# Attention two heads at a time, its softmax in steps of its own, and the order of transfers, weight splits and a carry flag

## The chip, the cores and the metric

The kernel runs on the 8 cores of one Trainium2 chip. Each core works on its own inputs and does not talk to the others. The time is that of the slowest core, in microseconds (us) on the device, and the median of the runs is what counts: 746.95 us for the kernel before, from 3 runs between 746.82 and 747.58 us.

## What is computed

One layer of a hybrid decoder for a prompt of 2048 positions and for 8 samples of 8 positions, in float32. Cut to what matters:

```python
h = rmsnorm(x); z = h @ w_in                 # columns shared out: qa ka va ga | xb gb | qc f ic gc
# A: 6 heads of 64, three strided windows (128,1), (512,4), (2048,16), merged by their softmax denominators
o_a = combine_by_denominator([branch(qa, ka, va, w, r) for w, r in DILATED]) * silu(ga)
# B: width-4 causal convolution, gates, linear recurrence h[t] = a[t] * h[t-1] + u[t]
o_b = rg_lru(causal_conv(xb)) * silu(gb)
# C: gated linear recurrence with a 128 x 64 state per head
o_c = hgrn2(silu(qc), f, ic) * silu(gc)
y = rmsnorm(x + concat(o_a, o_b, o_c) @ w_out)
```

The three windows become one softmax per query: a mask holds the logarithm of how many windows contain a key. Each core owns 256 prompt positions and one sample. It recomputes what it needs of the 1792 positions ahead of its own (`PRE`), padded with zeros, so all cores do the same amount of work.

## The kernel before, in words

**Products.** `w_in` is cut into 36 tiles of 128 columns. A float32 product is made of three matmuls of rounded float32 parts (`mm3`, L1389 to L1391). `plan()` writes out 148 products ("events", `P i`), each of 8 x 3 matmuls: 256 moving columns for most kinds, 384 for `v` and `ic`. They come in this order: events 0 to 40 are the keys and values of the seven earlier groups of 256 positions and of the own group (first pass); 41 to 58 (from `pO`) are queries, gates and `qc` of the own group; 59 to 99 (from `p2`) are `xb` and `ic` of all groups (second pass), five events to a group; 100 to 147 (from `p3`) are `f` (third pass). Everything else is a step hung behind an event in the list `post[i]`. Every engine walks through the same list of steps and does its part of each, so the list sets the order of every queue: TensorE's, VectorE's, ScalarE's, POOL's, and that of SP, which issues all transfers in order and stands still where one of them must wait.

**Attention.** It runs in the second pass, beside the products, in 12 blocks: one head and 128 queries each, against 768 near keys (`knear`) and, for each 32 queries, 2 x 80 far keys (`kfar`). `a1`: scores into the two PSUM banks of `SC` (L1531 near, L1534 far; contraction over the head's 64 rows), then VectorE's scale and mask into `a_s` (L1309) and the row maximum (L1311). `ax`: ScalarE's exponential with row sums (L984). `a4`: TensorE turns eight 128-column pieces of `a_s` into the banks `G` (L1543), ScalarE and VectorE copy them to `a_pt` (L990, L1315, L1316). `a6`: weights times values into `O` (L1553 near, L1557 far), with the probabilities as the stationary side and 64 value columns as the moving side; VectorE multiplies by the reciprocal sum (L1321, L1323). After the last block `a8` turns the result (L1563) and multiplies it onto the gate (L1329). Values come from HBM once per head (`load_v`, 512 KB in two transfers).

**Around it.** `s0` to `s5` are the sample's attention, between events 33 and 57: keys and values of the cache come in pieces through two buffers (`s_kv`), and the next piece is issued by SP at the step `s1` or `s5` that frees a buffer (L674, L584). `L` loads a group's rounded activations (2 MB, L569 and L570) for the second and third pass; `load_x` loads 128 positions of `x` in the first (L558); `D` stores a group's rounded activations (L645, L646); `out` of a value event stores it (L653). `W i` splits weight tile i in a rounded part (ScalarE, L870) and a rest (VectorE L1100, POOL L769). `l2`, `lx`, `l5`, `l6` and `lq` are the recurrence of B; `l5` first multiplies the first decay with a flag (L1288), since a core's first real group starts from zero, and on the own group works the sample's start value in (L1290, L1291), then scans (L1293). `f4` and `f6` belong to C in the third pass (L1166, L1476).

Of the kernel before, what the change touches and what calls it, by code (L numbers as in the profile page):

```python
# [25 lines left out]
KD = D // P  # L26
# [22 lines left out]
NBLK = NH * QT  # L49

# [38 lines left out]
def plan():  # L89
# [87 lines left out]
    post, E = defaultdict(list), len(ev)  # L177
# [125 lines left out]
def build(nc):  # L303
# [44 lines left out]
    v_st, v_new = [sb(f"v_st{r}", [P, AW]) for r in range(2)], sb("v_new", [NT, AW])  # L348
# [13 lines left out]
    for k, (name, bufs) in enumerate((("l_xc", l_xc), ("l_r", l_r), ("l_i", l_i), ("l_sq", l_sq))):  # L362
        bufs.append(nc.alloc_sbuf_tensor_at(f"{name}3", [P, NO], F32, offset=x_at + (16 * AW if k < 2 else 3 * 4 * KD * XW) + 4 * NO * (k % 2)))
    a_vf, a_vn, a_mask = sb("a_vf", [FC, CLS, HD]), sb("a_vn", [P, NEAR // P, HD]), sb("a_mask", [P, QT, SW])
    a_s, a_pt, a_o = sb("a_s", [P, SW]), sb("a_pt", [P, 8, P]), [sb(f"a_o{q}", [P, AW]) for q in range(QT)]
# [73 lines left out]
    for s in steps:  # L439
# [11 lines left out]
        elif s[0] == "a4":  # L451
            use(s + (0,), "a_t0", s[1] + 1)
            use(s + (1,), "a_t1", s[1] + 1)
# [20 lines left out]
    back = lambda g: NG - 1 - g  # L474
    n_xb, n_k, n_f = len(by_kind("xb")), len(by_kind("k")), len(f_events)
# [53 lines left out]
    def _(sp):  # L529
        dma = sp.dma_start  # L530

        def load_w(i):
# [39 lines left out]
        def load_v(h):  # L572

            c = slice(h * HD, (h + 1) * HD)
            if h == 0:
# [15 lines left out]
        for s in steps:  # L591
# [46 lines left out]
            elif k == "X3":  # L638
# [54 lines left out]
            elif k == "a6" and s[1] % 2 == 1 and s[1] + 1 < NBLK:  # L693
                load_v(s[1] // 2 + 1)
            elif k == "vi":

                sp.wait_ge(S["h_lo"], len(xs))
# [116 lines left out]
    def _(act):  # L814
        A = nc.scalar.activation
        for s in steps:
# [164 lines left out]
            elif k == "ax":  # L981
                b = s[1]
                act.wait_ge(S["a_max"], b + 1)
                A(a_s[:], a_s[:], ACT.Exp, bias=a_nm[:, b:b + 1], accum_out=a_l[:, b:b + 1]).then_inc(S["a_p"], 1)  # L984
            elif k == "a4":
                b = s[1]
                act.wait_ge(S["g_done"], g_use[s + (0,)] + 1)
                if b:
                    act.wait_ge(S["o_done"], o_nth[("a6", b - 1)])
                A(a_pt[:, 0:4, :].rearrange("p j q -> p (j q)"), bank(s + (0,))[:], ACT.Copy).then_inc(S["a_t0"], 1)  # L990
# [22 lines left out]
            elif k == "mx":  # L1013

                c = s[1]
                if c == 0:
                    act.wait_ge(S["z_done"], own_f[NH - 1]["i"] + 1)
                    act.wait_ge(S["a_mix"], QT)
# [20 lines left out]
    def _(dve):  # L1039
# [5 lines left out]
        for s in steps:  # L1045
# [199 lines left out]
            elif k == "l2":  # L1245
# [5 lines left out]
                if u >= LB:  # L1251
                    dve.wait_ge(S["l_ix"], u - LB + 1)
                if own:
# [27 lines left out]
            elif k == "l5":  # L1281
# [6 lines left out]
                link(TT(r_[:, 0:1], r_[:, 0:1], pc(PFLAG, g), ALU.mult))  # L1288
                if own:
                    link(STT(out=i_[:, OWN:OWN + 1], in0=r_[:, OWN:OWN + 1], scalar=pc(PH0, c), in1=i_[:, OWN:OWN + 1], op0=ALU.mult, op1=ALU.add))  # L1290
                    link(V.memset(r_[:, OWN:OWN + 1], 0.0))  # L1291
                first = 0.0 if g == 0 else l_last[:, c:c + 1]
                link(V.tensor_tensor_scan(l_h[:, 0:n], r_[:, 0:n], i_[:, 0:n], first, ALU.mult, ALU.add))  # L1293
                if own:
                    V.tensor_copy(small[:, c, 6:7], l_h[:, OWN - 1:OWN])
                    V.tensor_copy(small[:, c, 7:8], l_h[:, NO - 1:NO])
                    dve.wait_ge(S["gated"], 15)
                    TT(mix[:, 3 + c, :], mix[:, 3 + c, :], l_h[:], ALU.mult).then_inc(S["l_scan"], 1)
                else:
                    V.tensor_copy(l_last[:, c:c + 1], l_h[:, OWN - 1:OWN]).then_inc(S["l_scan"], 1)  # L1300
            elif k == "a1":

                b = s[1]
                dve.wait_ge(S["a_scored"], b + 1)
                if b == 0:
                    dve.wait_ge(S["am_in"], 16)
                else:
                    dve.wait_ge(S["g_done"], g_use[("a4", b - 1, 1)] + 1)
                STT(out=a_s[:], in0=SC[:, 0:SW], scalar=SCALE, in1=a_mask[:, b % QT, :], op0=ALU.mult, op1=ALU.add).then_inc(S["a_ev"], 1)  # L1309
                dve.wait_ge(S["a_ev"], b + 1)  # L1310
                V.reduce_max(a_nm[:, b:b + 1], a_s[:], AX, negate=True).then_inc(S["a_max"], 1)  # L1311
            elif k == "a4":
                b, g = s[1], bank(s + (1,))
                dve.wait_ge(S["g_done"], g_use[s + (1,)] + 1)
                V.tensor_copy(a_pt[:, 4:6, :].rearrange("p j q -> p (j q)"), g[:, 0:2 * P])  # L1315
                V.tensor_copy(a_pt[:FC, 6:8, :].rearrange("p j q -> p (j q)"), g[:FC, 2 * P:4 * P]).then_inc(S["a_t1"], 1)  # L1316
            elif k == "a6":
                b = s[1]
                h, qt = b // QT, b % QT
                dve.wait_ge(S["a_p"], b + 1)  # L1320
                link(V.reciprocal(a_rl[:, b:b + 1], a_l[:, b:b + 1]))  # L1321
                dve.wait_ge(S["o_done"], o_nth[s])
                TS(a_o[qt][:, h * HD:(h + 1) * HD], O[:, 0:HD], a_rl[:, b:b + 1], None, ALU.mult).then_inc(S["a_o"], 1)  # L1323
            elif k == "a8":
                qt = s[1]
                dve.wait_ge(S["o_done"], o_nth[s])
                for c in range(NCH):
                    dst = ri(mix[:, c, 0:OWN])[:, qt * (P // QI):(qt + 1) * (P // QI), :]
# [389 lines left out]
```

## Time and profile before

| | |
|---|---|
| median of 3 runs | 746.95 us |
| profiled execution, its own time | 748.84 us |
| its span on the slowest core (core 3) | 747.3 us |
| spans of the eight cores | 741.5 to 747.3 us |
| TensorE busy | 698.9 us, 94% |
| VectorE, ScalarE, POOL busy | 446.6, 368.9, 178.4 us |
| mean granted TensorE clock, core 3 | 0.977 of full |

Busy time of TensorE counts matmuls whose ends are modelled and which overlap, so it says that the engine had work, not how well it used it. What one group of matmuls takes is read from the start of its first to the start of the next group's first.

### The profile page before, as it was taken

How to read it: one execution, taken by the hardware profiler on the slowest of the kernel's cores; microseconds unless marked ns; L12 is line 12 of the kernel's file. 1: busy time of each engine (PE TensorE's matmuls, PEld its weight loads, DVE VectorE, ACT ScalarE, POOL GpSimd, SP SyncE). 2: the span in 40 equal slices, each digit the busy share in tenths (PEclk: the TensorE clock that was granted, in tenths of full speed). 3: DMA queues.
4: the chain of work that ended last, by engine and by line, in shares of the span. 5: the costliest groups of instructions: out<-in, count | busy, mean ns of one | idle time of the engine just before them, and what ended most of it. 6: DMA issues, size and time to landing. Idle time of an engine off the chain costs nothing.

```text
span 747.3 us, 16896 instructions; the slowest of 8 cores (741.5 to 747.3 us)
## 1 busy us (share of the span) xinstructions
PE 698.9 (94%) x5240; PEld 652.4 (87%) x5240; DVE 446.6 (60%) x1049; ACT 368.9 (49%) x805; POOL 178.4 (24%) x213
## 2 busy tenths in 40 slices
PE   1899989999999899999999999879999999999995
PEld 1899989998798899888898898678999999998995
DVE  6655645544463245655557457776867767689734
ACT  5433433434362165365556656755545545457532
POOL 0021422210002100000000003144533435358430
PEclk9999999999998799999999999998999999999999
DMA  7457894374776714505321501438130321302202
GB/s 221 148 190 253 272 306 173 134 208 148 226 230 197 203 37 135 152 28 147 73 102 30 162 22 57 131 105 271 55 114 22 135 82 55 114 23 86 87 1 80
DMA packets 38549, 97.44 MB, mean 130 GB/s; under 512 B 15464, under 2 KB 23936, under 8 KB 33200
## 3 DMA queue, kind: packets, MB, share of 16 engines
q1 hardware_dynamic: 38464, 96.37, 41.6%
q8 instruction: 46, 0.75, 0.4%
q14 instruction: 39, 0.32, 0.2%
HBM read 73.47 MB, written 23.28 MB: 129 GB/s over the span
## 4 chain that ended last, share of the span: by engine, by line
PE 75%; DMA 9%; DVE 7%; issue 3%; ACT 2%; POOL 1%; SPq 1%; DVEq 0%; ACTq 0%; POOLq 0%
PE z L1389 19%; PE z L1390 17%; PE z L1391 17%; PE g L1419 3%; PE g L1449 3%; PE sc L1531 2%; DMA d_v<-v_st 2%; PE sc L1476 2%; PE o L1553 2%; DMA x_raw<-x 2%; DMA s_kv<-vc 2%; PE g L1543 1%; PE sc L1460 1%; DVE x_raw L1089 1%; DMA d_lo<-h_lo 1%
## 5 line engine op out<-in xcount | busy, mean ns | idle before, releaser
L1389 PE MATMUL z<-h_hi,w_hi 128*128 128x256 f32 (+1 forms) x942 | 281.6, 299 | 9.2 <-DVE h_lo L1095 6.8
L1390 PE MATMUL z<-h_lo,w_hi 128*128 128x256 f32 (+1 forms) x942 | 271.8, 288 | 0.0
L1391 PE MATMUL z<-h_hi,w_lo 128*128 128x256 f32 (+1 forms) x942 | 271.4, 288 | 0.0
L1389 PEld LDWEIGHTS z<-h_hi,w_hi 128*128 128x128 f32 x942 | 184.7, 196 | 17.5 <-issue 14.2
L1390 PEld LDWEIGHTS z<-h_lo,w_hi 128*128 128x128 f32 x942 | 185.0, 196 | 0.2
L1391 PEld LDWEIGHTS z<-h_hi,w_lo 128*128 128x128 f32 x942 | 184.6, 196 | 0.0
L1389 PE MATMUL z<-w_hi,h_hi 128*128 128x384 f32 (+1 forms) x272 | 94.6, 348 | 0.0
L1391 PE MATMUL z<-w_hi,h_lo 128*128 128x384 f32 (+1 forms) x272 | 91.5, 336 | 0.0
L1390 PE MATMUL z<-w_lo,h_hi 128*128 128x384 f32 (+1 forms) x272 | 91.5, 336 | 0.0
L774 POOL TENSOR_TENSOR l_i<-l_i,l_sq 128x256 f32<-128x256 f32 (+1 forms) x24 | 18.6, 794 | 189.8 <-DVE l_sq L1280 189.8
L763 POOL TENSOR_TENSOR h_lo<-x_raw,h_hi 128x1024 fp32r<-128x1024 f32 (+1 forms) x14 | 34.0, 2428 | 116.4 <-ACT h_hi L853 116.4
L787 POOL TENSOR_TENSOR f_e<-f_e,f_l 128x256 f32<-128x256 f32 (+1 forms) x48 | 38.4, 800 | 93.0 <-ACT f_e L924 93.0
L1089 DVE SCALAR_TENSOR_TENSOR x_raw<-x_raw,par_sb,x_rs 128x128 f32<-128x128 f32 (+1 forms) x128 | 48.1, 449 | 10.5 <-ACT x_rs L846 10.4
L1389 PEld LDWEIGHTS z<-w_hi,h_hi 128*128 128x128 f32 (+1 forms) x272 | 49.7, 183 | 3.5 <-issue 2.1
L921 ACT ACTIVATE f_e<-z 128x256 f32<-128x256 f32 (+1 forms) x48 | 18.3, 381 | 67.3 <-PE z L1391 62.2
L1390 PEld LDWEIGHTS z<-w_lo,h_hi 128*128 128x128 f32 (+1 forms) x272 | 49.7, 183 | 2.0 <-issue 0.7
L1391 PEld LDWEIGHTS z<-w_hi,h_lo 128*128 128x128 f32 (+1 forms) x272 | 49.6, 182 | 1.7 <-issue 0.6
L1260 DVE TENSOR_SCALAR l_xc<-l_pad,par_sb 128x256 f32<-128x256 f32 x24 | 9.9, 413 | 56.6 <-ACT l_misc L908 56.3
L1138 DVE TENSOR_TENSOR_SCAN f_cum<-ones,f_e 128x256 f32<-128x256 f32 x42 | 38.3, 913 | 7.7 <-POOL f_e L787 7.7
L1100 DVE TENSOR_TENSOR w_lo<-w_big,w_hi 128x512 fp32r<-128x512 f32 x44 | 28.1, 688 | 22.6 <-ACT w_hi L870 22.1
L1262 DVE SCALAR_TENSOR_TENSOR l_xc<-l_pad,par_sb,l_xc 128x256 f32<-128x256 f32 x72 | 34.9, 485 | 7.8
L883 ACT ACTIVATE v_st<-z 128x384 f32<-128x384 f32 (+1 forms) x33 | 15.9, 483 | 36.9 <-PE z L1391 26.3
(276 smaller groups left out, 1215.6 us busy)
## 6 DMA issues: line engine op xcount, KB each, us to landing
h_hi<-d_hi SPq DMA_DIRECT2D x13, 1024.0 KB, 7.7
h_lo<-d_lo SPq DMA_DIRECT2D x13, 1024.0 KB, 10.2
w_big<-w SPq DMA_DIRECT2D x22, 512.0 KB, 6.2
x_raw<-x SPq DMA_DIRECT2D x15, 512.0 KB, 5.6
d_hi<-h_hi SPq DMA_DIRECT2D x7, 1024.0 KB, 6.4
d_lo<-h_lo SPq DMA_DIRECT2D x7, 1024.0 KB, 10.4
wo_raw<-wo SPq DMA_DIRECT2D x9, 512.0 KB, 4.0
d_v<-v_st SPq DMA_DIRECT2D x16, 192.0 KB
```

The costliest lines, as they stand in the source:

```text
L763: V.tensor_tensor(h_lo[x["slot"]][:, :, cols], x_view(x_raw[x["r"]], x["n"]), h_hi[x["slot"]][:, :, cols], ALU.subtract).then_inc(S["h_lo" ...
L774: V.tensor_tensor(l_i[u % LB][:, 0:n], l_i[u % LB][:, 0:n], l_sq[u % LB][:, 0:n], ALU.mult).then_inc(S["l_in"], 1)
L787: V.tensor_tensor(lg, lg, l1, ALU.subtract).then_inc(S["f_lg"], 1)
L1089: ins = STT(out=raw[:, c, :], in0=raw[:, c, :], scalar=pc(PN, c), in1=x_rs[i % 2][:, 0:n], op0=ALU.mult, op1=ALU.mult)
L1100: TT(lo, raw, hi, ALU.subtract).then_inc(S["w_lo_dve"], 1)
L1138: V.tensor_tensor_scan(cum[:, 0:n], keep, f_e[u % 2][:, 0:n], 0.0, ALU.mult, ALU.add).then_inc(S["f_cum"], 1)
L1262: ins = STT(out=dst, in0=src[:, j:j + n], scalar=tap, in1=dst, op0=ALU.mult, op1=ALU.add)
L1389: mm(dst, a_hi, b_hi, start=start, stop=False)
L1390: mm(dst, a_hi, b_lo, start=False, stop=False)
L1391: return mm(dst, a_lo, b_hi, start=False, stop=stop)
L1419: ins = mm(g[:w, t0:t0 + w], left[:, t0:t0 + w], right[:, t0:t0 + w], start=True, stop=True)
L1449: mm(bank(s + (x,))[:, 0:e["n"]], wbd[:, x, e["c"], :], l_xc[e["u"] % LB][:, 0:e["n"]], start=True, stop=True).then_inc(S["g_done"], 1)
```

## The change

The attention works on pairs: two heads of one 128-row tile and 128 queries, 6 pairs for 12 blocks. Its steps lie in slots of their own; the list `front` puts steps ahead of those of `post` behind the same event. The scores of a pair come in two parts (512 near keys; 256 near and the far ones), head x in PSUM bank x, with the two heads' matmuls in turn. `ar` multiplies the probabilities by the reciprocal sums ahead of the transposes. The first part of the transposes goes into `SC`, the second into `G`. In `a6` the values are the stationary side (64 columns) and the probabilities the moving one (128, or 32), and the two heads write the two halves of `O`'s partitions, already turned; `a8` and `a_o` go. Values are loaded once per pair of heads (3 x 1 MB). Further: `load_x` from `x` tile 7 on moves from `X3` to its own step `LX`, two or three events later; the first two `L` move from 8 and 14 events behind `pO` to 7 ahead and 3 behind; `s1` and `s5` move to `front`; the splits `W 34` and `W 35` move two events later; in `l5` the flag is multiplied onto the carried state, and the sample is a scan of its own. `a_vn` and one `a_s` now lie over `x_raw`, and some waits follow from that.

```diff
@@ plan
-            post[max(last, pO + 2 + 6 * (v - own_visit))].append(("L", v))
+            at = {1: pO - 7, 2: pO + 3}.get(v - own_visit, pO + 2 + 6 * (v - own_visit))
+            post[max(last, at)].append(("L", v))
...
+        post[e0 + 4] += [("LX", s), ("LX", s + 1)]
...
-        post[max(users[i - SLOTS]) + max(0, 2 * (i - NW) + 5)].append(("W", i))
+        post[max(users[i - SLOTS]) + max(0, 2 * (i - NW) + 7) * (i >= NW - 2)].append(("W", i))
...
-        post[pO + 4 + k] += [("s1", k)]
+        front[pO + 4 + k] += [("s1", k)]
...
-        post[pO + 12 + r] += [("s5", r)]
-
-    post[p2 + 2] += [("a1", 0)]
-    post[p2 + 3] += [("ax", 0)]
-    for b in range(NBLK):
-        b0 = p2 + 5 * (b // 2) + 5 + 3 * (b % 2)
-        post[b0] += [("a4", b)] + ([("a1", b + 1)] if b + 1 < NBLK else [])
-        post[b0 + 1] += [("a6", b)] + ([("ax", b + 1)] if b + 1 < NBLK else [])
-    post[b0 + 2] += [("a8", 0)]
-    post[b0 + 4] += [("a8", 1)]
+        front[pO + 12 + r] += [("s5", r)]
+
+    for n in range(NPR):
+        b0 = p2 + 6 + 5 * n
+        post[b0 - 4] += [("a1", n, 0)]
+        front[b0 - 3] += [("a1", n, 1)]
+        front[b0 - 2] += [("ax", n)]
+        front[b0 - 1] += [("ar", n)]
+        for part in range(2):
+            front[b0 + 2 * part] += [("a4", n, part)]
+            post[b0 + 2 * part + 1] += [("a6", n, part)]
...
-        steps += post[i]
+        steps += front[i] + post[i]
@@ SP
+                sp.wait_ge(S["h_lo"], len(xs))
             else:
-                sp.wait_ge(S["o_done"], o_nth[("a6", 2 * h - 1)])
+                sp.wait_ge(S["a_used"], 2 * QT * c)
+            c = slice(c * P, (c + 1) * P)
...
-            elif k == "X3":
+            elif k == "LX" or k == "X3" and s[1] < 2:
                 load_x(s[1] + XR)
...
             elif k == "vi":
-                sp.wait_ge(S["h_lo"], len(xs))
+                sp.wait_ge(S["a_used"], 2 * NPR)
@@ VectorE
+                if u == LB - 1:
+                    dve.wait_ge(S["v_store0"], v_stored(0, NV))
...
-                link(TT(r_[:, 0:1], r_[:, 0:1], pc(PFLAG, g), ALU.mult))
+                first = 0.0 if g == 0 else l_last[:, c:c + 1]
                 if own:
-                    link(STT(out=i_[:, OWN:OWN + 1], in0=r_[:, OWN:OWN + 1], scalar=pc(PH0, c), in1=i_[:, OWN:OWN + 1], op0=ALU.mult, op1=ALU.add))
-                    link(V.memset(r_[:, OWN:OWN + 1], 0.0))
-                first = 0.0 if g == 0 else l_last[:, c:c + 1]
-                link(V.tensor_tensor_scan(l_h[:, 0:n], r_[:, 0:n], i_[:, 0:n], first, ALU.mult, ALU.add))
+                    V.tensor_tensor_scan(l_h[:, OWN:NO], r_[:, OWN:NO], i_[:, OWN:NO], pc(PH0, c), ALU.mult, ALU.add)
+                link(V.tensor_tensor_scan(l_h[:, 0:OWN], r_[:, 0:OWN], i_[:, 0:OWN], first, ALU.mult, ALU.add))
...
-                    V.tensor_copy(l_last[:, c:c + 1], l_h[:, OWN - 1:OWN]).then_inc(S["l_scan"], 1)
+                    TT(l_last[:, c:c + 1], l_h[:, OWN - 1:OWN], pc(PFLAG, g + 1), ALU.mult).then_inc(S["l_scan"], 1)
...
+            elif k == "ar":
+
+                for x in range(2):
+                    b = 2 * s[1] + x
+                    dve.wait_ge(S["a_p"], b + 1)
+                    link(V.reciprocal(a_rl[:, b:b + 1], a_l[:, b:b + 1]))
+                    TS(a_s[x][:], a_s[x][:], a_rl[:, b:b + 1], None, ALU.mult).then_inc(S["a_pn"], 1)
@@ TensorE, a1
+                halves = (slice(0, HD), slice(HD, P))
+                for x, rows in enumerate(halves):
+                    ins = mm(SC[:, x * 512:x * 512 + k1 - k0], qT[rows, c, qt * P:(qt + 1) * P], knear[rows, c, k0:k1], start=True, stop=True)
+                if part:
+                    for y in range(4):
+                        r = (qt * 4 + y) * 2
+                        for x, rows in enumerate(halves):
+                            ins = mm(SC[y * 32:(y + 1) * 32, x * 512 + k1 - k0:x * 512 + SW - k0], qT[rows, c, qt * P + y * 32:qt * P + (y + 1) * 32],
+                                     kfar[rows, c, r:r + 2, :].rearrange("p r i -> p (r i)"), start=True, stop=True)
@@ TensorE, a6
-                for j in range(NEAR // P):
-                    mm(O[:, 0:HD], a_pt[:, j, :], a_vn[:, j, :], start=j == 0, stop=False)
+                for j in range(4 * part, min(4 * part + 4, NEAR // P)):
+                    for x, rows in enumerate(halves):
+                        ins = mm(O[rows, 0:P], a_vn[:, j, rows], a_pt[x][:, j % 4, :], start=j == 0, stop=False, skip_group_check=True)
+                if part:
+                    for y in range(4):
+                        cols = slice(y * 32, (y + 1) * 32)
+                        for a in range(2):
+                            for x, rows in enumerate(halves):
+                                ins = mm(O[rows, cols], a_vf[:, (qt * 4 + y) * 2 + a, rows], a_pt[x][:FC, 2 + a, cols], start=False, stop=a == 1,
+                                         skip_group_check=True)
```

## Rows read from the trace of the kernel before

**Rows 1.** Windows: span, busy us (count) of PE, PEld, DVE, ACT, POOL; clock, DMA share, GB/s.

```profile
257.00:455.00 198.00, 197.36 (x1512) 175.64 (x1511) 110.75 (x246) 110.02 (x235) 15.07 (x19) 1.00 0.32 89
...
455.00:512.00 57.00, 48.00 (x309) 42.63 (x309) 43.24 (x116) 35.73 (x79) 21.50 (x26) 0.91 0.43 130
```

**Rows 2.** Timeline of PE, one block of attention: start us, us, instruction, count.

```profile
280.84 1.03 PE L1543 MATMUL g<-ident_sb,a_s 128*128 128x128 f32 x8
281.81 1.55 PE L1531 MATMUL sc<-knear,qT 64*128 64x512 f32 x4
283.29 0.48 PE L1534 MATMUL sc<-kfar,qT 64*32 64x160 f32 x8
283.69 0.44 PE L1389 MATMUL z<-w_hi,h_hi 128*128 128x384 f32 x1
...
287.99 1.45 PE L1553 MATMUL o<-a_vn,a_pt 128*128 128x64 f32 x12
289.36 0.45 PE L1557 MATMUL o<-a_vf,a_pt 80*32 80x64 f32 x16
289.81 0.35 PE L1389 MATMUL z<-h_hi,w_hi 128*128 128x256 f32 x1
```

**Rows 3.** Timeline of PE: first instructions behind a wait, idle before them and releaser in brackets.

```profile
105.88 0.76 PE L1443 MATMUL g<-x_sum,ones 128*128 128x128 f32 x2 [2.42 <-DVE x_sum L1081]
...
238.10 2.25 PE L1599 MATMUL o<-s_pt,s_kv 128*128 128x48 f32 x12 [1.77 <-DMA s_kv<-vc]
...
248.02 1.95 PE L1599 MATMUL o<-s_pt,s_kv 128*128 128x48 f32 x12 [2.31 <-DMA s_kv<-vc]
...
456.35 0.52 PE L1563 MATMUL o<-ident_sb,a_o 128*128 128x128 f32 x3 [0.64 <-DVE a_o L1323]
...
477.16 1.22 PE L1449 MATMUL g<-l_xc,wbd_sb 128*128 128x264 f32 x3 [2.49 <-DVE small_sb L1267]
...
503.68 0.63 PE L1476 MATMUL sc<-vi,f_kdt 128*128 128x64 f32 x4 [3.16 <-DVE f_kdt L1166]
```

**Rows 4.** Windows, columns as in rows 1: four stretches shortly behind waits of rows 3.

```profile
105.60:109.00 3.40, 3.12 (x14) 3.15 (x15) 3.35 (x14) 1.73 (x3) 0.00 (x0) 0.50 1.01 411
...
238.70:245.50 6.80, 6.80 (x33) 6.75 (x32) 0.58 (x1) 0.00 (x0) 0.04 (x1) 0.50 0.95 308
...
248.90:255.70 6.80, 6.80 (x32) 6.62 (x32) 1.62 (x7) 0.00 (x0) 0.10 (x1) 0.50 0.32 99
...
504.90:511.70 6.80, 5.66 (x27) 5.61 (x28) 4.72 (x11) 3.28 (x10) 5.12 (x9) 0.50 0.93 269
```

**Rows 5.** Timeline of SP's queue, two issues: start us, us, transfer, count.

```profile
77.32 2.69 SPq L558 DMA_DIRECT2D x_raw<-x  x2
...
231.62 0.33 SPq L569 DMA_DIRECT2D h_hi<-d_hi  x1
```

**Rows 6.** The chain that ended last, five pieces in order of time: start us, us.

```profile
85.14 17.07 DMA d_v<-v_st
...
235.26 12.62 DMA s_kv<-vc
...
498.12 0.60 DVE w_lo L1100
...
500.78 0.16 DVE l_r L1288
...
501.55 0.78 DVE l_sq L1293
```

**Rows 7.** Groups by line and shape, VectorE and ScalarE: count, busy us, mean ns, idle.

```profile
L1311 DVE TENSOR_REDUCE a_stat<-a_s 128x1 f32<-128x928 f32 x12 | 13.4, 1120 | 1.2
L1309 DVE SCALAR_TENSOR_TENSOR a_s<-sc,a_mask 128x928 f32<-128x928 f32 x12 | 13.4, 1114 | 3.6 <-PE sc L1534 3.6
...
L984 ACT ACTIVATE a_s<-a_s,a_stat 128x928 f32<-128x928 f32 x12 | 12.8, 1065 | 0.0
...
L1351 DVE TENSOR_SCALAR s_s<-s_s,s_l 48x1288 f32<-48x1288 f32 x1 | 0.9, 883 | 0.1
```

More of the change, by code:

```diff
@@ L49 @@
 NBLK = NH * QT
+NPR = NCH * QT
+NFAR = 512
 SFAR = WIN - DILATED[1][0]
@@ L347, in build @@
     small = sb("small_sb", [P, NCH, 8])
-    v_st, v_new = [sb(f"v_st{r}", [P, AW]) for r in range(2)], sb("v_new", [NT, AW])
+    v_st, v_new_at = [sb(f"v_st{r}", [P, AW]) for r in range(2)], end
+    v_new = sb("v_new", [NT, AW])
     shared = end
@@ L474, in build, with a_turned @@
     back = lambda g: NG - 1 - g
+    def a_turned(s, x):
+        n, part = s[1:]
+        if part:
+            return bank(s + (x,))[:], (S["g_done"], g_use[s + (x,)] + 1)
+        return SC[:, x * 512:(x + 1) * 512], (S["a_turn"], 2 * n + x + 1)
     n_xb, n_k, n_f = len(by_kind("xb")), len(by_kind("k")), len(f_events)
@@ L1306, in _ @@
+                dve.wait_ge(S["a_scored"], 2 * n + part + 1)
+                if n == 0:
                     dve.wait_ge(S["am_in"], 16)
+                    dve.wait_ge(S["h_lo"], len(xs))
                 else:
[L1308 to L1311, printed above, removed]
-            elif k == "a4":
[L1313 to L1328, printed above, removed]
-                    ins = TT(dst, O[:, c * P:(c + 1) * P].rearrange("p (r i) -> p r i", i=QI), dst, ALU.mult)
-                ins.then_inc(S["a_mix"], 1)
@@ L1518, in _ @@
             elif k == "a1":
-                b = s[1]
-                h, qt = b // QT, b % QT
-                c, rows = h // 2, slice((h % 2) * HD, (h % 2 + 1) * HD)
-                if b == 0:
+                n, part = s[1:]
+                c, qt = n // QT, n % QT
+                if n == 0 and part == 0:
                     pe.wait_ge(S["k_out"], n_k)
@@ L1525, in _ @@
                     pe.wait_ge(S["s_ev"], 5)
-                if b:
-                    pe.wait_ge(S["a_ev"], b)
-                q = qT[rows, c, qt * P:(qt + 1) * P]
-                for k0 in range(0, NEAR, 512):
-                    k1 = min(k0 + 512, NEAR)
-                    mm(SC[:, k0:k1], q, knear[rows, c, k0:k1], start=True, stop=True)
-                for x in range(4):
-                    r = (qt * 4 + x) * 2
-                    ins = mm(SC[x * 32:(x + 1) * 32, NEAR:SW], q[:, x * 32:(x + 1) * 32],
-                             kfar[rows, c, r:r + 2, :].rearrange("p r i -> p (r i)"), start=True, stop=True)
+                else:
+                    pe.wait_ge(S["a_ev"], 4 * n + 2 * part)
@@ L1536, in _ @@
                 ins.then_inc(S["a_scored"], 1)
             elif k == "a4":
-                pe.wait_ge(S["a_p"], s[1] + 1)
+                n, part = s[1:]
+                pe.wait_ge(S["a_pn"], 2 * n + 2)
                 blocks = [(j * P, P) for j in range(NEAR // P)] + [(NEAR, FC), (NEAR + FC, FC)]
-                for part in range(2):
-                    g_free(s + (part,))
+                if part == 0:
+                    pe.wait_ge(S["a_ev"], 4 * n + 4)
+                for x in range(2):
+                    if part:
+                        g_free(s + (x,))
@@ L1542, in _ @@
                     for j, (k0, w) in enumerate(blocks[4 * part:4 * part + 4]):
-                        ins = turn(bank(s + (part,))[:w, j * P:(j + 1) * P], a_s[:, k0:k0 + w], ident[:])
-                    ins.then_inc(S["g_done"], 1)
+                        ins = turn(a_turned(s, x)[0][:w, j * P:(j + 1) * P], a_s[x][:, k0:k0 + w], ident[:])
+                    ins.then_inc(S["g_done" if part else "a_turn"], 1)
             elif k == "a6":
-                b = s[1]
-                h, qt = b // QT, b % QT
@@ L1548, in _ @@
-                pe.wait_ge(S["a_t0"], b + 1)
-                pe.wait_ge(S["a_t1"], b + 1)
-                pe.wait_ge(S["av_in"], 32 * (h + 1))
-                o_free(s)
-                for j in range(NEAR // P):
-                    mm(O[:, 0:HD], a_pt[:, j, :], a_vn[:, j, :], start=j == 0, stop=False)
-                for x in range(4):
-                    rows = slice(x * 32, (x + 1) * 32)
-                    for a in range(2):
-                        ins = mm(O[rows, 0:HD], a_pt[:FC, 6 + a, rows], a_vf[:, (qt * 4 + x) * 2 + a, :], start=False, stop=a == 1)
@@ L1558, in _ @@
-                ins.then_inc(S["o_done"], 1)
-            elif k == "a8":
-                pe.wait_ge(S["a_o"], NBLK)
-                o_free(s)
-                for c in range(NCH):
-                    ins = turn(O[:, c * P:(c + 1) * P], a_o[s[1]][:, c * P:(c + 1) * P], ident[:])
-                ins.then_inc(S["o_done"], 1)
+                n, part = s[1:]
+                c, qt = n // QT, n % QT
+                pe.wait_ge(S["a_t0"], 2 * n + part + 1)
+                pe.wait_ge(S["a_t1"], 2 * n + part + 1)
@@ L1565, in _ @@
+                ins.then_inc(S["a_used"], 1)
             elif k == "s1":
```

110 lines of the change are left out of this document (79 added, 31 removed).

## The prediction, made before the changed kernel was run

> **What bounds the kernel now.** I read the busy times by stage first. In the second pass, where the attention runs, TensorE has work for 197.36 of 198 us at the full granted clock, while VectorE and ScalarE have 110.75 and 110.02 us of it [rows 1]: there only less work for TensorE shortens anything. In the passage to the third pass, 455 to 512 us, TensorE works 48.00 of 57 us and its clock averages 0.91 [rows 1]: there waits count. Next I read one block of attention on TensorE's timeline, from start to start of the groups [rows 2]: eight transposes 281.81 - 280.84 = 0.97 us; near scores 1.48 (to 283.29); far scores 0.40 (to 283.69); near values 1.37 (287.99 to 289.36); far values 0.45 (to 289.81). A block is 4.67 us and twelve are 56 us, all on the path. Then I looked for TensorE's waits: 2.42 us at 105.88, 1.77 and 2.31 at 238.10 and 248.02, 0.64 at 456.35, 2.49 at 477.16, 3.16 at 503.68 [rows 3]. Shortly behind four of them stand stretches of 3.40 or 6.80 us in which the granted clock is 0.50, the lower of its two levels (1.2 for 2.4 GHz) [rows 4]. I count half of such a stretch as lost.
>
> Where the waits come from: SP was held at 77.32 for 2.69 us by two loads of `x` that wait for POOL [rows 5]; the value store that it then issued late, behind other transfers, took 17.07 us [rows 6], and ScalarE, which needs that buffer, came late to the next norm. At 231.62 SP put a 2 MB load of activations [rows 5] ahead of a piece of the sample's cache, which then took 12.62 us from 235.26 [rows 6]. At 503.68 TensorE waits for VectorE, which had a weight split and two own-group scans in its queue first (498.12 to past 502) [rows 6].
>
> **The change, part by part**, per pair against two blocks of before.
>
> *Scores.* Matmuls of one head, on one half of the rows, follow each other: the near part takes 4 instructions with 1536 columns in 1.48 us, 0.96 ns per column. The far part takes 8 instructions with 1280 columns in 0.40 us, 0.31 ns per column [rows 2]. So instructions on different quarters of the output columns overlap about threefold, in float32. After the change the two heads lie on different halves of the rows and in different banks. No row has two row halves at once, so I bound it: if they overlap fully, a pair's near scores cost 1.48, else 2.96; the far ones 0.40 to 0.80. I take 1.48 and 0.50, because the far scores, the nearest row, do overlap. 3.76 becomes 1.98; a second entry costs some 0.1. Gain 1.7, bounds 0 and 1.8.
>
> *Values.* The near ones now hold 64 columns and move 128: 24 instructions with 3072 columns, at 0.96 ns 2.9 us if nothing overlaps and half that, 1.45, if the two column halves do, as the far scores' quarters do. 2.74 becomes 1.4. The far ones are 32 instructions for 32: at today's 0.45 / 16 = 0.028 us each 0.9, as now; with two column groups at once for four it could be 1.8, with half the columns moved 0.45. I take 0.9. Gain 1.3, bounds -0.9 and 1.8.
>
> *Transposes* stay sixteen a pair. *`a8`* goes: the wait of 0.64 and twice 0.52 [rows 3], 1.7 us. Together 6 x (1.7 + 1.3) + 1.7 = 19.7: **20 us**.
>
> *Softmax.* `ar` adds twelve multiplications of 928 columns, 0.88 x 928 / 1288 = 0.64 us each; two masks of 1.11 become four shorter ones, some 0.2 more a pair [rows 7]. That is 9 us on VectorE, less the small ones that go: some 118 of 178 us, beside TensorE's work, so nothing. The chain from the last score to the first transpose is two masks 1.1, a maximum 1.12, two exponentials 1.07 with their sums, a multiplication, some 6 us, and three events lie between; one event of 384 columns takes 4.30 (283.69 to 287.99) [rows 2], one of 256 by its columns 2.9, so the three are some 10. Without that cover it would be the slow rival below. On ScalarE the two exponentials now stand ahead of the event's evacuation, some 2.5 us; three banks for products cover that.
>
> *Values from HBM.* Three loads of 1 MB for six of half that, each let go by the last `a6` of its pair row and needed three events later. One goes out behind a 2 MB load; at the 2 MB in 12.62 us that rows 6 show at worst that is late, at usual rates not. Nothing, at worst 3 us once.
>
> *First-pass loads.* `LX` lets the value stores and `D` go ahead. The wait at 105.88 and half of 3.40 [rows 3, 4] are 4.1 us: **4**, bounds 0 and 4.1. SP can't come late for `x` itself: five buffers, and each tile is used five or more events on.
>
> *Sample attention.* In `front`, SP issues each cache piece before it stands in `W`'s wait for a split, some 2 us earlier, and the 2 MB loads lie far ahead. The waits 1.77 + 2.31 and half of twice 6.80 [rows 3, 4] are 10.9 us. One `L` now goes out just ahead of the third key piece and may cost it 1 to 2 us: I take **9**, bounds 3 and 11. VectorE's evacuation for the sample stands ahead of the gates; the banks cover it.
>
> *Flag and splits.* Each own scan loses a chain from 500.78 to 501.55 and gains a short scan, net 0.6; one split of 0.60 [rows 6] moves out from ahead of the wait at 503.68. Of 3.16 about **2** goes; the rest of that wait and the one at 477.16 stay, and I count no clock. Bounds 0 and 8 (both waits and half of 3.4 + 6.8). `W 35`, two events later, has ScalarE, POOL and VectorE to pass before event 106: at worst 2 us. Other scans are off the path. The waits of `vi`, `l2` and the mask are met long before.
>
> **The sum** is 20 + 4 + 9 + 2 = 35 us against the profiled execution's own 748.84, 713.8; the median of the runs is 1.9 lower, so **712 us**.
>
> **Rivals.** *Row halves take turns.* Then near scores cost 1.48 more a pair, 8.9 in all: 721. For it: no row shows two row halves together. Against: column groups do overlap in rows 2. The Trainium skill (TensorE: Matmul & The Clock Gate, Part 3) states that small matmuls on different row groups run at once, 3.07 times for four; by that this rival falls. *The waits move.* Each gain outside the attention is a wait taken away, and the next one may stand right behind it: then 20 alone remain, 727. For it: SP, VectorE and ScalarE are each in order, and 0.91 of the clock [rows 1] was lost behind several waits, not one. Against: each wait in rows 3 has its own late transfer or queue. Both rivals together: 736. *The softmax chain sets the pace (slower).* In each pair TensorE stands at the first transpose until `ar` is done. A wait of 2 to 3 us is followed by some 6.8 at half clock [rows 3, 4], half of that lost, so it costs about 6; six of them eat the 35. It decides from waits near 2.5 us a pair, a chain of about 13 us (the 10 of cover and 2.5) against my 6; with 3.5 us each the time is 753. The Trainium skill (TensorEngine Tiling (Array Packing), PSUM Bottleneck) warns of this: packing speeds up TensorE but not the evacuation. Against it: VectorE has 87 us of slack in 198 [rows 1], and no wait of TensorE inside the second pass stands in rows 3.
>
> **How the numbers follow.** Forecast 0.61; row halves in turn 0.17; waits moved 0.13; both 0.04; slower 0.05. About 1.5 us, 0.2%, is what a measurement can tell from no change; only a tail between the last two cases lies within it, 0.01 taken from the slow one, so faster 0.95, same 0.01, slower 0.04. The range runs from 702, the forecast with the clock of the passage (5) and the far values (up to 2.7 by the bound 0.45) won as well and 2 more from the cache pieces, to 729, past the second rival. What is left out is part of both together, the slow case and the edges.
>
> **What would show it.** Right: near scores of a pair take some 1.5 us in two parts, near values 1.4; the half-clock stretches near 106, 239 and 249 us are gone, the second pass is 18 us shorter with TensorE still busy throughout, the wait for `f_kdt` is near 1 us. Wrong: near scores near 3 us a pair; waits for `a_s` at the transposes; TensorE waiting for `s_kv` still; a late `w_lo` ahead of event 106.

## The result, and the profile after

The kernel after takes 736.62 us in the median (4 runs, 734.02 to 739.09), the one before 747.27 beside it: a ratio of 0.9858, 95% interval 0.983 to 0.9886. It is 10.6 us faster where 35 were forecast. Some executions are slower, with a die at a lower clock; all times, ratios and rows here and below are from executions (for e8's rows, from a core) outside that state, of which e5 and e8 have two each, and e5 no interval.

The profiled execution after has a span of 732.5 us against 747.3, so 14.8 less; its own time, 734.02, is the shortest of its runs, and the profiled one of before was above its median. So these two traces lie some 4 us further apart than the medians; ratios and times compare medians, rows compare the traces.

I cut both spans at the same places in the program, the ends of the last matmul of an event's product. To event 61, ahead of the attention: 264.8 us before, 252.6 after, a gain of 12.2. From event 61 to 93, the six pairs with their products: 184.6 and 185.0. From 93 to 106, the passage: 66.6 and 63.2. The rest: 231.3 and 231.7. So the transfers brought nearly what they should (13 forecast), and the attention, from which 20 of the 35 were to come, brought nothing. The windows of these two middle stretches, before and then after (columns as in [rows 1]):

```profile
264.80:449.40 184.60, 183.96 (x1394) 163.03 (x1393) 101.78 (x228) 103.34 (x217) 13.26 (x18) 1.00 0.31 87
449.40:516.00 66.60, 57.60 (x395) 51.29 (x394) 50.34 (x134) 42.18 (x93) 23.60 (x30) 0.92 0.43 129
```

```profile
252.60:437.60 185.00, 173.59 (x1383) 155.70 (x1382) 106.98 (x228) 103.55 (x223) 14.17 (x18) 0.96 0.27 89
437.60:500.80 63.20, 55.36 (x400) 49.75 (x400) 45.38 (x108) 42.12 (x93) 22.36 (x28) 0.92 0.36 127
```

TensorE, which had work in all but 0.6 us of the second pass, now has none in 11.4 of 185, and its clock is 0.96 in place of 1.00. Yet its own work did shrink. One pair on the timeline of PE after, which answers to [rows 2] (a pair there is two blocks):

```profile
281.44 1.09 PE L1608 MATMUL o<-a_pt,a_vn 128*64 128x128 f32 x16
282.47 1.13 PE L1577 MATMUL sc<-knear,qT 64*128 64x512 f32 x4
283.52 0.44 PE L1431 MATMUL z<-w_hi,h_hi 128*128 128x384 f32 x1
...
288.76 0.70 PE L1577 MATMUL sc<-knear,qT 64*128 64x256 f32 x4
289.39 0.50 PE L1582 MATMUL sc<-kfar,qT 64*32 64x160 f32 x16
289.89 0.35 PE L1431 MATMUL z<-h_hi,w_hi 128*128 128x256 f32 x1
...
293.79 0.66 PE L1608 MATMUL o<-a_pt,a_vn 128*64 128x128 f32 x8
294.28 1.08 PE L1614 MATMUL o<-a_pt,a_vf 80*64 80x32 f32 x32
295.29 0.38 PE L1431 MATMUL z<-h_hi,w_hi 128*128 128x256 f32 x1
```

From start to start, a pair's near scores take 1.05 + 0.63 = 1.68 us (1.48 forecast), its far scores 0.50 (0.50), its near values 1.03 + 0.49 = 1.52 (1.4), its far values 1.01 (0.9). Together 4.71, where two blocks of before took 7.40: 2.7 us less per pair, 16 in six. What ate them are waits that were not there. Five of the waits of PE after (us in total, times, longest); the second and the fifth were there before too, with 4.6 and 2.5:

```profile
PE sc L1595 <- DVE a_s L1354: 7.5, 3, 2.8
PE sc L1520 <- DVE f_kdt L1195: 4.4, 4, 3.1
PE sc L1577 <- DVE a_s L1341: 3.6, 3, 1.9
PE sc L1624 <- DMA s_kv<-kc: 3.2, 1, 3.2
PE g L1491 <- DVE small_sb L1298: 2.9, 2, 2.0
```

The first, 7.5 us at L1595, is the first transpose of the second, fourth and sixth pair waiting for `ar`; the third is the second part of the scores waiting until VectorE has scaled the first part (L1341) in the other three. With three of these six waits the granted clock falls to 0.50, the lower level of 1.2 GHz, on this core (windows after):

```profile
262.40:265.80 3.40, 3.40 (x11) 3.06 (x10) 3.31 (x5) 2.12 (x5) 0.00 (x0) 0.50 0.00 0
361.30:364.70 3.40, 2.90 (x11) 2.75 (x12) 2.99 (x7) 0.61 (x2) 0.00 (x0) 0.51 0.00 0
419.40:426.20 6.80, 5.98 (x24) 5.65 (x25) 3.74 (x8) 3.20 (x7) 0.00 (x0) 0.50 0.00 0
```

Waits of 11.1 us and half of 13.6 at the lower clock, 6.8, are 17.9: the whole gain of the attention. It is an upper estimate, since two of the stretches begin inside a wait (419.40, where the transposes come at 420.22). Why `ar` comes late stands in VectorE's queue in the second pair (timeline of DVE after):

```profile
290.14 1.09 DVE L1341 SCALAR_TENSOR_TENSOR a_s<-sc,a_mask 128x416 f32<-128x416 f32 x2 [0.39 <-PE sc L1582]
291.15 2.13 DVE L1347 TENSOR_REDUCE a_stat<-a_s 128x1 f32<-128x928 f32 x2
...
298.55 0.41 DVE L1291 TENSOR_SCALAR l_xc<-l_pad,par_sb 128x256 f32<-128x256 f32 x1 [4.27 <-ACT l_misc L930]
299.08 1.67 DVE L1293 SCALAR_TENSOR_TENSOR l_xc<-l_pad,par_sb,l_xc 128x256 f32<-128x256 f32 x3
300.67 0.37 DVE L1372 TENSOR_TENSOR mix<-o,mix 128x128 f32<-128x128 f32 x1
300.96 0.68 DVE L1322 TENSOR_TENSOR_SCAN l_sq<-l_r,l_i 128x256 f32<-128x256 f32 x1
...
301.85 0.75 DVE L1322 TENSOR_TENSOR_SCAN l_sq<-l_r,l_misc,l_i 128x256 f32<-128x256 f32 x1
...
303.96 0.70 DVE L1354 TENSOR_SCALAR a_s<-a_s,a_stat 128x928 f32<-128x928 f32 x1
```

and ScalarE's beside it (timeline of ACT after):

```profile
292.33 1.28 ACT L1007 ACT_TABLE_LOAD   x1 [2.76 <-DVE a_stat L1347]
293.63 1.07 ACT L1007 ACTIVATE a_s<-a_s,a_stat 128x928 f32<-128x928 f32 x1
...
294.70 1.05 ACT L1007 ACTIVATE a_s<-a_s,a_stat 128x928 f32<-128x928 f32 x1
...
297.66 0.36 ACT L927 ACTIVATE l_pad<-z 128x256 f32<-128x256 f32 x1
...
298.20 0.17 ACT L930 ACTIVATE l_misc<-z 128x3 f32<-128x3 f32 x1
```

The second exponential is done at 295.75, and VectorE has nothing to do. But the next steps in its queue belong to the slot before `ar`: `l2`, which waits for `l_pad`, which ScalarE copies only behind the exponentials and a gate, at 298.4; then the gate multiplication and two scans of `l5`. `ar` ends at 304.66, 14.8 us behind the last score (289.89), and TensorE starts the transposes at 304.92, 2.34 us late. VectorE stood idle for 4.27 us in front of work that `ar` did not need. In the fourth and sixth pair the way is 14.8 and 15.2 us, in the other three 10.6 to 12.0.

### The profile page after: what moved, and what is told of

Same layout as the page of the kernel before. It is cut to its first block, busy times and chain, and to the rows that moved or that the text cites. A ratio compares the mean times of both kernels' runs of the same rounds, so it can differ in the third digit from the quotient of the medians.

```text
span 732.5 us, 16824 instructions; the slowest of 8 cores (722.8 to 732.5 us)
## 1 busy us (share of the span) xinstructions
PE 677.3 (92%) x5234; PEld 635.2 (87%) x5234; DVE 446.8 (61%) x1025; ACT 368.9 (50%) x811; POOL 179.2 (24%) x213
## 4 chain that ended last, share of the span: by engine, by line
PE 74%; DVE 10%; issue 5%; ACT 4%; DMA 4%; POOL 1%; DVEq 1%; ACTq 0%; SPq 0%; POOLq 0%
PE z L1431 19%; PE z L1432 18%; PE z L1433 18%; PE g L1461 3%; PE g L1491 3%; PE sc L1520 2%; DVE x_raw L1118 2%; DMA a_vn<-d_v 2%; DMA s_kv<-kc 1%; PE sc L1504 1%; DVE l_xc L1293 1%; DVE f_cum L1167 1%; PE sc L1577 1%; DMA x_raw<-x 1%; DVE l_sq L1322 1%
## 5 line engine op out<-in xcount | busy, mean ns | idle before, releaser
L1432 PE MATMUL z<-h_lo,w_hi 128*128 128x256 f32 (+1 forms) x942 | 269.1, 286 | 0.0
L1431 PEld LDWEIGHTS z<-h_hi,w_hi 128*128 128x128 f32 x942 | 182.2, 193 | 16.5 <-issue 14.1
L1432 PEld LDWEIGHTS z<-h_lo,w_hi 128*128 128x128 f32 x942 | 182.2, 193 | 0.3
L1433 PEld LDWEIGHTS z<-h_hi,w_lo 128*128 128x128 f32 x942 | 181.7, 193 | 0.0
L1118 DVE SCALAR_TENSOR_TENSOR x_raw<-x_raw,par_sb,x_rs 128x128 f32<-128x128 f32 (+1 forms) x128 | 50.2, 466 | 12.5 <-ACT x_rs L868 12.5
L791 POOL TENSOR_TENSOR w_lo<-w_raw,w_hi 128x512 fp32r<-128x512 f32 x6 | 8.1, 1343 | 92.9 <-ACT w_hi L892 92.9
```

The lines of the kernel that those rows point to most:

```text
L1118: ins = STT(out=raw[:, c, :], in0=raw[:, c, :], scalar=pc(PN, c), in1=x_rs[i % 2][:, 0:n], op0=ALU.mult, op1=ALU.mult)
L1431: mm(dst, a_hi, b_hi, start=start, stop=False)
L1432: mm(dst, a_hi, b_lo, start=False, stop=False)
L1433: return mm(dst, a_lo, b_hi, start=False, stop=stop)
```

## Experiments

Theory "queue": `ar` is late because of what stands ahead of it. Rival "chain": masks, maximum, exponentials and multiplication are too long in themselves for the three events between. And each other part of the change is priced alone.

**e1, e2: the same steps, earlier in the list.** e1 puts `ar` right behind the exponentials; e2 also puts the first part's scale and mask ahead of the `l2` of its event.

```diff
-        front[b0 - 2] += [("ax", n)]
-        front[b0 - 1] += [("ar", n)]
+        front[b0 - 2] += [("ax", n), ("ar", n)]
```

and for e2 besides:

```diff
-        post[b0 - 4] += [("a1", n, 0)]
+        front[b0 - 4] += [("a1", n, 0)]
```

> The kernel after, with the step that multiplies by 1/l (ar) put right behind the two exponentials, one event earlier. Theory 'queue': ar comes late because VectorE first works off l2 and two l5 of the slot before, which themselves wait for ScalarE behind the exponentials. Then the three waits for a_s at the first transposes (7.5 us in all) go, and with them some of the half clock behind them (two to three stretches of 3.40 or 6.80 us, half lost): 8 to 12 us less than the kernel after, 725 to 729. Rival 'chain': the masks, the maximum and the exponentials are themselves too long for the three events; then the waits stay above 1.5 us each, or come back at the masks of part 0, and the time is within 3 us of the kernel after (734 to 739). Rival 'another in line': the waits move to what now stands behind ar (l2, so the gates' products), and the time is the same or longer.

> As e1_norm_early, and the first part's scale and mask (a1 part 0) moves ahead of the l2 of its event. Theory 'queue': the three waits of part 1's scores for part 0's mask (3.6 us in all) go as well, with half of three stretches of 3.40: a further 3 to 8 us less than e1_norm_early, 718 to 725. Rival 'chain': no further change, within 2 us of e1_norm_early.

Measured: e1 724.8 us, ratio 0.9697 (0.9674 to 0.9721); e2 721.4, ratio 0.9652 (0.9627 to 0.9676). In e1 no wait for `ar` is left, in e2 none for a mask either. No instruction was added or dropped: 15 us came from the order alone. The second pair on the timeline of DVE (kernel e4 below, which has the order of e2):

```profile
285.40 1.09 DVE L1340 SCALAR_TENSOR_TENSOR a_s<-sc,a_mask 128x416 f32<-128x416 f32 x2 [0.39 <-PE sc L1581]
286.41 2.13 DVE L1346 TENSOR_REDUCE a_stat<-a_s 128x1 f32<-128x928 f32 x2
...
290.43 0.91 DVE L1353 TENSOR_SCALAR a_s<-a_s,a_stat 128x928 f32<-128x928 f32 x1
...
291.51 0.70 DVE L1353 TENSOR_SCALAR a_s<-a_s,a_stat 128x928 f32<-128x928 f32 x1
293.81 0.42 DVE L1290 TENSOR_SCALAR l_xc<-l_pad,par_sb 128x256 f32<-128x256 f32 x1 [1.59 <-ACT l_misc L929]
```

and of PE:

```profile
284.65 0.50 PE L1581 MATMUL sc<-kfar,qT 64*32 64x160 f32 x16
...
297.64 1.03 PE L1594 MATMUL sc<-ident_sb,a_s 128*128 128x128 f32 x8
```

From the last score (285.15) to the last multiplied column (292.21) it is now 7.1 us, in all pairs but the first (9.8) 7.1 to 7.4; the transposes come at 297.64, 5.4 later. So the chain is 7, the cover 12.5, and `l2`, which stands behind `ar` now, still finds VectorE waiting for ScalarE (1.59 us). Rival "chain" has fallen.

**e3: all but the attention.** The kernel before with the transfers, the flag and the splits of the change.

> The kernel before with everything of the change except the attention: the transfers reordered, the flag folded, the two splits moved. Theory: the attention as changed brings nothing net, and all of the gain of 10.6 us is from the rest: 732 to 738. Rival: the attention brings a good part and the rest is eaten by it elsewhere: 741 or more. A third case: the attention costs time net (its waits and their half clock outweigh its savings): under 732.

Measured: 736.3 to 737.7 us, ratio 0.9856 (0.9829 to 0.9883), the same as the kernel after. The attention of the change was worth nothing as it was ordered, and against e3 that of e2 is worth 15.2 by the ratios. Windows of the second pass and the passage in e3:

```profile
256.30:440.30 184.00, 183.48 (x1395) 163.36 (x1394) 98.93 (x211) 103.34 (x217) 12.98 (x18) 1.00 0.29 88
440.30:503.40 63.10, 55.59 (x395) 50.24 (x394) 48.23 (x120) 42.07 (x93) 23.48 (x29) 0.95 0.37 121
```

**e4: e2 with the second load of activations later.**

```diff
-            at = {1: pO - 7, 2: pO + 3}.get(v - own_visit, pO + 2 + 6 * (v - own_visit))
+            at = {1: pO - 7, 2: pO + 8}.get(v - own_visit, pO + 2 + 6 * (v - own_visit))
```

> As e2_norm_mask_early, and the second load of activations (visit 9) goes out five events later, behind the last key piece instead of ahead of the first. Theory: the third key piece is late (3.2 us) because of that load; the wait for s_kv goes: 2 to 4 us less than e2_norm_mask_early. Rival: the piece is late for another reason (the weights of each event beside it), or the load then makes the value pieces late: no change or longer, with a wait for s_kv at the values.

Measured: 715.2 us, ratio 0.9564 (0.9542 to 0.9585). The wait for `s_kv` is gone and nothing came in its place: 6 us less than e2, where 2 to 4 were expected. In e2 the wait alone is 3.8, and in the 6.8 us behind it (199.5 to 206.3) the mean granted clock is 0.75, which is 1.7 more; e4 has 1.00 there. Its windows, for the same two stretches:

```profile
250.80:419.00 168.20, 167.90 (x1382) 151.06 (x1381) 106.94 (x226) 103.48 (x223) 13.57 (x18) 1.00 0.32 100
419.00:482.30 63.30, 55.72 (x402) 50.06 (x401) 46.12 (x110) 42.10 (x93) 23.15 (x29) 0.92 0.37 118
```

The second pass is 16.4 us shorter than before with TensorE busy throughout. The passage is no shorter than in e3, though e3 still has `a8` in it: TensorE waits there 0.86 and 2.01 us for `l2` where e3 has one wait of 1.67, and 2.98 for `f_kdt` where e3 has 2.07. The passage takes 63.3 us in e5 too, at a mean clock of 0.97 where e4 has 0.92, so the clock does not set it either.

**e5: the heads one after the other.** As e4; far scores and values loop over the head outside and over keys inside (the loops of the near values are shown, the far ones change alike).

```diff
-                for j in range(4 * part, min(4 * part + 4, NEAR // P)):
-                    for x, rows in enumerate(halves):
+                for x, rows in enumerate(halves):
+                    for j in range(4 * part, min(4 * part + 4, NEAR // P)):
```

> As e4_and_load_later, but within a group of matmuls the two heads of a pair come one after the other instead of by turns: far scores, near values and far values; the near scores stay as they are. Theory: the gain at the values comes from two column halves of the output working at once, and only neighbours in the queue can: near values then cost about twice their 9.1 us over the six pairs, so 8 to 10 us more, and the far ones up to 4 more, 723 to 729. Rival: the heads work at once (or don't) whatever their order, and the gain is from the wider rows alone: within 2 us of e4_and_load_later (713 to 717).

Measured: 728.97 and 729.55 us, 14 more than e4. The second pass takes 182.8 us, as good as before's 184.6. Groups of PE by line and shape, e4:

```profile
L1607 PE MATMUL o<-a_pt,a_vn 128*64 128x128 f32 x144 | 10.5, 281 | 0.0
L1613 PE MATMUL o<-a_pt,a_vf 80*64 80x32 f32 x192 | 6.5, 221 | 0.0
L1576 PE MATMUL sc<-knear,qT 64*128 64x256 f32 x24 | 4.2, 428 | 0.0
L1581 PE MATMUL sc<-kfar,qT 64*32 64x160 f32 x96 | 3.0, 308 | 0.0
```

and e5:

```profile
L1606 PE MATMUL o<-a_pt,a_vn 128*64 128x128 f32 x144 | 17.3, 281 | 0.0
L1611 PE MATMUL o<-a_pt,a_vf 80*64 80x32 f32 x192 | 12.8, 221 | 0.0
L1576 PE MATMUL sc<-knear,qT 64*128 64x256 f32 x24 | 8.4, 428 | 0.0
L1580 PE MATMUL sc<-kfar,qT 64*32 64x160 f32 x96 | 5.7, 308 | 0.0
```

The same instructions of the same length, 1.65 to 2 times the busy time: two heads on different halves work at once where they are neighbours in the queue, and else hardly. I had left the 256-column scores out of the expectation; far scores now stand between their heads, so they double too. Where the heads of the values meet, some still overlap (timeline of PE in e5, second part of the first pair):

```profile
291.00 0.89 PE L1611 MATMUL o<-a_pt,a_vf 80*64 80x32 f32 x13
291.68 0.32 PE L1606 MATMUL o<-a_pt,a_vn 128*64 128x128 f32 x1
291.73 0.28 PE L1611 MATMUL o<-a_pt,a_vf 80*64 80x32 f32 x2
```

The first near value of the second head starts at 291.68, ahead of the last three far values of the first, although it stands behind them in the kernel; it does so in every pair. Of the 16.4 us that e4 gains in the second pass, 14.6 are this turn-taking; hardly any is the wider rows.

**e6: the obstacle moved instead of the victim.** The kernel after, with the scans of `l5` one event later.

```diff
-            post[p3 + 2 if e["i"] >= p3 - 4 else e["i"] + 4] += [("l5", x) for x in pair_of(e)]
+            post[p3 + 2 if e["i"] >= p3 - 4 else e["i"] + 5] += [("l5", x) for x in pair_of(e)]
```

> The kernel after, with ar where it stands there, and the recurrence's scans (l5) one event later: for the odd pairs they then stand behind ar in VectorE's queue, while l2 still stands ahead of it. Theory 'queue': what holds ar is the sum of what stands ahead of it; two scans with their carries are 1.8 us, so the three waits for a_s at the first transposes (2.5 to 2.95 us) shrink to 0.7 to 1.2 each, and the time is 4 to 9 us less than the kernel after (728 to 733). Rival: the scans were only filling the time in which VectorE would have waited for the exponentials anyway; then the waits stay over 2 us, and the time is within 2 us of the kernel after. For the even pairs the scans may now stand ahead of a mask; that would show as a longer wait for the first part's mask.

Measured: 732.6 to 733.9 us, ratio 0.9807 (0.9789 to 0.9826), 3.8 less than the kernel after by the ratios and just short of the 4 expected. The waits for `ar` fell as expected, the longest to 1.1 us, though they are now five (3.7 us in all). `l2` still stands ahead. But the scans stand in new places, and new waits came near the passage, 3.5 us for ScalarE's `l_r` and 2.7 for its `f_kd`. So the scans' share is confirmed; as a repair it is the poorer one, and its gain is less than the 5.1 us over which the runs of the kernel after spread.

**e7, e8: two parts undone, from e4.** e7 issues the loads of `x` in `X3` again; e8 multiplies the flag in ahead of each scan again.

```diff
-        post[e0 + 4] += [("LX", s), ("LX", s + 1)]
...
-            elif k == "LX" or k == "X3" and s[1] < 2:
+            elif k == "X3":
```

and e8, the core of it:

```diff
+                link(TT(r_[:, 0:1], r_[:, 0:1], pc(PFLAG, g), ALU.mult))
...
-                link(V.tensor_tensor_scan(l_h[:, 0:OWN], r_[:, 0:OWN], i_[:, 0:OWN], first, ALU.mult, ALU.add))
+                link(V.tensor_tensor_scan(l_h[:, 0:n], r_[:, 0:n], i_[:, 0:n], first, ALU.mult, ALU.add))
...
-                    TT(l_last[:, c:c + 1], l_h[:, OWN - 1:OWN], pc(PFLAG, g + 1), ALU.mult).then_inc(S["l_scan"], 1)
+                    V.tensor_copy(l_last[:, c:c + 1], l_h[:, OWN - 1:OWN]).then_inc(S["l_scan"], 1)
```

> As e4_and_load_later, with the loads of x issued in the step where they were before (behind the norm of the tile five back, so that SP waits for POOL ahead of the value stores). Theory: the wait of 2.42 us near 106 and its half clock come back: 3 to 5 us more than e4_and_load_later, 718 to 720. Rival: the value store was late for another reason, and the time stays within 1.5 us (714 to 717).

> As e4_and_load_later, with the carry flag multiplied into the first column as before, ahead of each scan, and the own group's scan in one piece of 264 columns. Theory: the fold took 0.6 to 0.7 us off each own scan, and two of them stand ahead of the copy that TensorE waits for at f_kdt: that wait grows by 1 to 1.5 us from 3.1, and the time by 1 to 3 us (716 to 718). Rival: the wait for f_kdt is set by ScalarE and the long cumulative scan ahead, not by the length of the own scans: the wait stays within 0.5 us and the time within 1 (714 to 716).

Measured: e7 717.7 us, ratio 0.9598 (0.9579 to 0.9617): the wait near 106 is back with 2.44 us, without a stretch at the lower clock on that core. That is some 2.5 us for the loads, 1 less than the traces before and after show at event 34 (153.4 and 149.9). e8: 717.6 and 718.4 us, ratio 0.9603 (0.9576 to 0.9631); on core 5 the wait for `f_kdt` is 4.78 us in place of 2.98 in e4. Both came out near their theory (e7 just under its 3 to 5 us), but the intervals of e4, e7 and e8 overlap: 2 to 3 us each is a reading of medians, not more.

**e9: the last two scans earlier.** From e4, `l5` of events 95 and 96.

```diff
-            post[p3 + 2 if e["i"] >= p3 - 4 else e["i"] + 4] += [("l5", x) for x in pair_of(e)]
+            post[p3 - 1 if e["i"] >= p3 - 4 else e["i"] + 4] += [("l5", x) for x in pair_of(e)]
```

> As e4_and_load_later, with the last two own scans (l5 of events 95 and 96) issued three events earlier, right behind their inputs, where VectorE waits for ScalarE anyway. Theory: the wait of 3.1 us for f_kdt in the passage is VectorE's queue (a weight split and these two scans, 2.9 us, ahead of the copy); it shrinks to under 0.7 us, and the half clock of 6.80 behind it goes with it or partly: 3 to 6 us less than e4_and_load_later, 709 to 712. Rival: the copy also waits for the long cumulative scan, which waits for ScalarE; then the wait stays over 2 us and the time within 1 us (714 to 716).

Measured: 713.5 us, ratio 0.9547 (0.9519 to 0.9576), 1.7 less than e4 in the median and within both intervals. Both were wrong in part: the wait for `f_kdt` is gone from the passage, and a new one of 2.88 us, for `f_kd`, came ahead of its place, at 461.21. The two scans now stand in VectorE's queue (454.24 to 458.4) ahead of its part of `f_kd`: again a step that was moved holds up what stands behind it.

**e10, e11: the chain made longer.** From e4: three (e10) and five (e11) multiplications by 1 ahead of each head's multiplication.

```diff
+                    for _ in range(3):
+                        link(TS(a_s[x][:], a_s[x][:], 1.0, None, ALU.mult))
```

> As e4_and_load_later, with each head's multiplication by 1/l preceded by three multiplications by 1, so that the way from the last score to the last multiplied column is longer by some 4.6 us (from 7.1 to 7.4 us, to about 12). In e4_and_load_later the first transposes come 5.1 to 5.5 us after ar has ended (3.1 in the first pair). Theory 'cover': what is hidden is hidden whole; no wait for a_s over 0.5 us except in the first pair (some 1.5), and the time is the same within 2 us (713 to 718), although VectorE works 28 us more. Rival 'load': VectorE's work itself delays evacuations, and every us added shows in part: 5 us or more longer, with waits of TensorE for other steps of VectorE.

> As e10_chain_plus_3, with five multiplications by 1 per head: the way is some 7.7 us longer, about 15 us, as long as in the odd pairs of the kernel after (14.8 to 15.2) and longer than the cover of 12.5. Theory 'cover': now TensorE waits 2 to 3 us for a_s at the first transposes in every pair (some 15 us in six), with half clock behind most of them: 15 to 30 us more than e4_and_load_later, 730 to 745. Rival 'load': no step between e10 and e11; the time grows by about the same for each multiplication.

Measured: e10 725.7 to 727.7 us, ratio 0.9717 (0.9686 to 0.9748); e11 749.1, ratio 1.0015 (1.0001 to 1.003). For `ar` alone the cover holds whole: with chains of 11.6 to 11.9 us e10 waits once, in the first pair, 1.3 us. But the time grew by 11 us by the ratios, so the rival "load" is right there: TensorE waits 5.0 us for VectorE's copies of the transposes and 3.5 for the convolution. In e11 the chains are 14.6 to 14.9 us, and each pair waits (waits of PE, then the window of the second pass):

```profile
PE sc L1596 <- DVE a_s L1355: 16.0, 6, 4.3
```

```profile
249.50:454.40 204.90, 183.75 (x1383) 162.80 (x1382) 146.88 (x287) 103.68 (x223) 14.36 (x18) 0.92 0.26 82
```

The second pass takes 36.7 us more than in e4: 16.0 are these waits, 4.8 five waits for the convolution, and the rest is about what the clock of 0.92 over 204.9 us comes to (16.4). The time came out above the 745 expected, the step between e10 and e11 with it: 22 us for two multiplications, after 11 for three. So a chain of 15 us in all six pairs, with the work on VectorE that makes it here, takes back all of e4's gain; the kernel after had it in three.

## Why the prediction was wrong

- **What bounds the kernel**: right for the second pass. Only less work for TensorE shortened it, once nothing else held it.
- **Scores and values**: right in size, 2.7 us a pair for 3.0. The near scores overlap over row halves (1.68 us a pair, where one head alone took 1.48), so the rival of row halves in turn fell; e5 shows what it would have cost for the 256-column part, 8.4 us in place of 4.2. The Trainium skill (TensorE: Matmul & The Clock Gate, Part 3) states that matmuls start and end in the order of the queue. For the starts e5 does not bear that out to the letter: 291.68 for a value of the second head, 291.73 for one that stands ahead of it, and the measurement decides. The reach is short all the same, 17.3 us against 10.5 for the same near values.
- **`a8`**: 1.7 us forecast, about nothing gained. I had called it on the path; the passage takes as long without it (e3 and e4: 63.1 and 63.3 us), since TensorE comes to its next wait, for VectorE or ScalarE, sooner.
- **Softmax: the step that failed.** I put `ar` at "nothing", as work "beside TensorE's", with a chain of "some 6 us" and "three events" of cover. Both terms were fair: 7.1 us alone, with 1.28 for ScalarE's table load that I had left out, and a cover of 12.5 where I had put 10. What I left out is the queue: I counted the instructions that `ar` depends on, and not those that stand ahead of it in VectorE's order, nor that one of these waits for ScalarE behind the very exponentials. With them the way was 14.8 to 15.2 us in three pairs. The slow rival named the point, about 13 us, and priced a wait at 6; it came true by halves, in three pairs of six. That three times 6 is the 18 us lost is luck: its three waits and the lower clock with them are 7.5 + 5.1, and the rest is the waits for the first part's scale. I had spoken against it with VectorE's 87 us of slack, which is an average and says nothing of when. That VectorE has to scale the first part of the scores before TensorE can write the second I had not costed at all: the 3.6 us at L1577, and 1.7 at the lower clock.
- **Values from HBM**: one wait of 0.3 us; 2.6 in e1. Within the bound.
- **First-pass loads**: 4 forecast, 3.5 in the traces, some 2.5 by e7.
- **Sample attention**: 9 forecast, 8.7 in the traces (12.2 to event 61 less 3.5). The late third key piece was foretold at 1 to 2 and waits 3.2 in the kernel after; with the load moved, e4 gains 6 over e2.
- **Flag and splits**: 2 forecast, 3.5 alone (the passage is 66.6 before, 63.1 in e3). In the kernel after the wait for `f_kdt` is 3.08 for 3.16 [rows 3], since TensorE comes to it sooner; and a weight split still stands ahead of the copy, another one.
- **The waits move**: true of the passage (e9), not of the first pass; in the sample one key piece waits 3.2 us where before it waited 1.0, and the rest of the gain stayed.

The sum of 35 with 18 taken back by the softmax, 1.7 by `a8`, and what the sizes missed by gives some 14; the traces show 14.8, the medians 10.6. That the median of 736.6 is what the prediction gives for its first two rivals together, 736, is chance: the row halves did work at once, and the waits moved in the passage alone. e4, which is the change with three steps put elsewhere, is 32.6 us faster than before by its ratio, e9 33.9.

## What to carry to other kernels

Cost a step that is added ahead of the bottleneck engine by its place in its own engine's queue: write down what the list puts ahead of it there, and what each of those waits for. Slack in the mean does not cover it; an idle engine can stand in front of the wrong step. And when small matmuls are to work at once, look at the order in which they are issued.

## What the runs showed of the hardware

Matmuls on different halves of the array, each 281 ns by the trace, overlap as neighbours (10.5 us for 144) and, but for the few where the two heads meet, not behind each other's group (17.3). For 256-column scores on two row halves the same step is a factor of 2.0 (4.2 and 8.4 us).

Starts need not follow the order in the kernel: in e5 a matmul for the other column half starts at 291.68, ahead of three that stand before it (291.73 to 291.85).

The clock was the second price of waiting: in e11 waits of 16.0 us in six places and 4.8 in five went with some 16 us lost to a mean clock of 0.92. It was less in the kernel after, where waits of 11.1 us went with at most 6.8.
